# Attention and gating laid inside the input projection of a two-layer encoder trunk

## What was changed

The columns of the input projection are put in another order on the host: queries and keys of C, queries and keys of A (in five slots), the values of both with B's v and u behind them. TensorE does the pieces of mixers C and A between the steps of slots 4 to 8 (the table `inside`: at slot c, before tile t and row block k). The output projection has slots of 4 row blocks by 512 columns, and its first part takes mixer C's rows while A and B are finished. A column of ones beside each head's values gives the sum of the exponentials. Exponentials of C are kept in the place of its bias, and A's bias is made ahead on GpSimd, as is the end of B's layer norm. A slot is evacuated by one engine, not by two. On ScalarE and VectorE the conversion of slot c + 3 stands behind the work of slot c. The diff, cut:

```diff
-COL_AQ, COL_AK, COL_AV = 0, 384, 512
-COL_BU, COL_BV = 640, 896
-COL_CQ, COL_CK, COL_CV = 1152, 1536, 1920
 IN_WIDTH = 2304
...
+COL_CQ, COL_CK, COL_AQ, COL_AK, COL_V, COL_BV, COL_BU = 0, 384, 768, 1152, 1280, 1800, 2056
+VH = HEAD + 1
+V_HEADS = 8
+PROJ = COL_BU + 256
+QK_SLOTS = 5
+HN_STEPS = 8
 PIECES = 4
...
+TURNS = 9
+GROUP_C, GROUP_A, GROUP_B = 0, 1, 2
+OUT_GROUPS = ((0, COL_CQ, 384), (384, COL_AQ, 384), (768, COL_BU, 256))
...
+            def make_bias(l):
+                pool.wait_ge(s["dist_made"], 6)
+                for h in range(AQ):
+                    slope = 2.0 ** (-8.0 * (h + 1) / AQ)
+                    nc.gpsimd.tensor_scalar(S[:, h, :], dist[:, :], -slope, None, ALU.mult).then_inc(s["bias_made"], 1)
+            def make_ones(l):
+                if l > 0:
+                    pool.wait_ge(s["slot_used"], BASE_IN[l])
+                nc.gpsimd.memset(vs[:, :, :, HEAD], 1.0).then_inc(s["ones_made"], 1)
...
+            def normalise_b(l):
+                pool.wait_ge(s["b_var"], l + 1)
+                mean_eps(var_b, var_b, 1.0 / HEAD)
+                power(rs_b, var_b, "b_rs")
+                pool.wait_ge(s["b_rs"], l + 1)
+                flat = proj[:, :, COL_BV:COL_BU]
+                bv = flat.rearrange("p t (g d) -> p t g d", d=HEAD)
+                r4 = rs_b.rearrange("p (t g) -> p t g", t=TILES).unsqueeze(3).broadcast_to([P, TILES, BG, HEAD])
+                nc.gpsimd.tensor_tensor(bv, bv, r4, ALU.mult).then_inc(s["pool_b"], 1)
+                pool.wait_ge(s["pool_b"], 2 * l + 1)
+                nc.gpsimd.tensor_tensor(flat, flat, lng[:, :].unsqueeze(1).broadcast_to([P, TILES, 256]), ALU.mult)\
+                    .then_inc(s["pool_b"], 1)
+                pool.wait_ge(s["pool_b"], 2 * l + 2)
+                nc.gpsimd.tensor_tensor(flat, flat, lnb[:, :].unsqueeze(1).broadcast_to([P, TILES, 256]), ALU.add)\
+                    .then_inc(s["b_normed"], 1)
...
+                square_qk(0)
+                high_to(base + 3)
+                square_qk(1)
+                high_to(base + 4)
+                square_qk(2)
+                high_to(base + 5)
+                warm(ACT.Exp)
+                square_qk(3)
+                act.wait_ge(s["qkg_scaled"], l + 1)
+                qk_copy(2, 0, 2, 2, 1)
+                qk_copy(3, 2, 1, 2, 2).then_inc(s["qkT_a"], 1)
+                if l == 0:
+                    act.wait_ge(s["router_loaded"], LANDING)
+                    nc.scalar.activation(wr_hl[:, :, 0:EXPERTS], wr[:, :].rearrange("p (k e) -> p k e", k=KD), ACT.Copy)\
+                        .then_inc(s["router_high"], 1)
+                high_to(base + 6)
+                exps(0)
+                exps(1)
+                exps(2)
+                square_qk(4)
+                exps(3)
+                exps(4)
+                exps(5)
+                pt_copy(0)
+                high_to(base + 7)
                 pt_copy(2)
+                act.wait_ge(s["ones_made"], l + 1)
+                take_v(5)
+                qk_copy(6, 6, 2, 0, 5).then_inc(s["qkT_a"], 1)
                 pt_copy(4)
...
+                high_to(base + 8)
+                take_v(6)
+                for n in range(CH, CH + AQ):
                     exps(n)
...
+                nc.scalar.activation(esink, esink, ACT.Exp).then_inc(s["esink_ready"], 1)
+                pt_copy(6)
+                high_to(base + 9)
+                take_b(7, COL_BV)
+                pt_copy(8)
+                act.wait_ge(s["o_ready"], 2 * l + 1)
+                square_group(GROUP_C)
                 pt_copy(10)
...
+                take_b(8, COL_BU)
+                first_turned = TURNS * l + 5
                 for t in range(TILES):
...
+                    group_high(GROUP_C, t, cturned_h, ps[:, 2 + t, 0:384], first_turned + t)
+                high_to(base + 10)
+                high_to(base + 11)
+                act.wait_ge(s["o_ready"], 2 * l + 2)
+                square_group(GROUP_A)
+                act.wait_ge(s["b_out"], BG * (l + 1))
+                square_group(GROUP_B)
                 for t in range(TILES):
...
+                    group_high(GROUP_A, t, th[:, 3:6, :], ps[:, 4 + t, 0:384], first_turned + 2 + t)
...
+                take(0)
+                low_to(base + 3)
+                sum_squares(0)
+                take(1)
+                scale_qk(0)
+                sum_squares(1)
+                low_to(base + 4)
+                take(2)
+                scale_qk(1)
+                sum_squares(2)
+                low_to(base + 5)
+                dve.wait_ge(s["param_loaded"], 7 * LANDING * (l + 1))
+                nc.vector.tensor_scalar(qkg[:, 0:4:2], qkg[:, 0:4:2], HEAD ** -0.5, None, ALU.mult)\
+                    .then_inc(s["qkg_scaled"], 1)
+                scale_qk(2)
+                take(3)
+                dve.wait_ge(s["qkg_scaled"], l + 1)
+                qk_copy(4, 3, 2, 3, 3)
+                qk_copy(5, 5, 1, 3, 4).then_inc(s["qkT_d"], 1)
+                sum_squares(3)
+                if l == 0:
+                    dve.wait_ge(s["router_high"], 1)
+                    nc.vector.tensor_tensor(wr_hl[:, :, EXPERTS:], wr[:, :].rearrange("p (k e) -> p k e", k=KD),
+                                            wr_hl[:, :, 0:EXPERTS].bitcast(F32), ALU.subtract)\
+                        .then_inc(s["router_split"], 1)
+                score(0)
+                score(1)
+                score(2)
+                minus_max(0, 3)
+                low_to(base + 6)
+                take(4)
+                score(3)
+                score(4)
+                score(5)
+                minus_max(3, 6)
+                scale_qk(3)
+                sum_squares(4)
+                low_to(base + 7)
                 pt_copy(1)
...
+                scale_qk(4)
+                pt_copy(3)
+                qk_copy(7, 8, 1, 0, 6)
+                qk_copy(7, 9, 1, 1, 6, 256).then_inc(s["qkT_d"], 1)
+                low_to(base + 8)
+                for n in range(6, 10):
+                    score(n)
+                    if n == 8:
+                        pt_copy(5)
+                minus_max(6, 10)
+                score(10)
+                score(11)
+                minus_max(10, 12)
+                low_to(base + 9)
+                pt_copy(7)
+                weigh(0, COL_CQ)
+                dve.wait_ge(s["evac_a"], 4 * l + 3)
                 m4 = mean_b.rearrange("p (t g) -> p t g", t=TILES)
                 link("b_chain", nc.vector.tensor_reduce(m4, bv, AX_X, ALU.add))
                 link("b_chain", nc.vector.tensor_scalar(mean_b, mean_b, 1.0 / HEAD, None, ALU.mult))
                 link("b_chain", nc.vector.tensor_tensor(bv, bv, m4.unsqueeze(3).broadcast_to([P, TILES, BG, HEAD]),
                                                         ALU.subtract))
+                pt_copy(9)
+                norm_group(GROUP_C)
                 link("b_chain", nc.vector.tensor_tensor(centred, bv, bv, ALU.mult))
                 nc.vector.tensor_reduce(var_b.rearrange("p (t g) -> p t g", t=TILES), centred, AX_X, ALU.add)\
                     .then_inc(s["b_var"], 1)
...
+                pt_copy(11)
+                first_turned = TURNS * l + 5
+                for t in range(TILES):
+                    group_low(t, cturned_h, cturned_l, ps[:, 2 + t, 0:384], first_turned + t)
+                weigh(CH, COL_AQ)
+                low_to(base + 10)
+                low_to(base + 11)
                 dve.wait_ge(s["b_psum"], l + 1)
+                dve.wait_ge(s["evac_a"], 4 * l + 4)
                 for g in range(BG):
                     u = proj[:, :, COL_BU + g * HEAD:COL_BU + (g + 1) * HEAD]
...
+                    nc.vector.scalar_tensor_tensor(u, ps[:, 6, :].rearrange("p (t c) -> p t c", t=TILES)[:, :, g * HEAD:(g + 1) * HEAD],
                                                    bs[:, g:g + 1], u, ALU.add, ALU.mult).then_inc(s["b_out"], 1)
...
+                norm_group(GROUP_A)
                 for t in range(TILES):
...
+                    group_low(t, th[:, 3:6, :], tl[:, 3:6, :], ps[:, 4 + t, 0:384], first_turned + 2 + t)
+                norm_group(GROUP_B)
+                dve.wait_ge(s["turned_high"], first_turned + 4)
+                nc.vector.tensor_tensor(tl[:, 6:8, :], ps[:, 7, :].rearrange("p (k n) -> p k n", k=2),
+                                        th[:, 6:8, :].bitcast(F32), ALU.subtract).then_inc(s["turned_ready"], 1)
+                low_to(after + 4)
...
+                piece(0, 0)
+                piece(0, 1)
+                piece_low(0, 0)
+                piece_low(0, 1)
+                piece(1, 0)
+                piece(1, 1)
+                piece_low(1, 0)
+                piece_low(1, 1)
+                low_to(after + 5)
...
+            def out_part(j, c, t, ks):
+                for k in ks:
+                    xh, xl = (cturned_h, cturned_l) if k < 3 else (th, tl)
+                    rows = slice(t * P, (t + 1) * P)
```

(246 more changed lines are left out.)

472 lines of the change are left out of this document (179 added, 293 removed).

## What the kernel has to compute

```python
for l in range(DEPTH):                       # DEPTH = 2
    h = rms_norm(x, g_mix[l])
    proj = jnp.matmul(h, w_in[l])            # 1024 -> 2304
    aq, ak, av, bu, bv, cq, ck, cv = jnp.split(proj, IN_SPLITS, axis=-1)
    o_a = mixer_a(aq, ak, av, qn_a[l], kn_a[l], sinks_a[l])   # 6 query heads, 2 key heads of 64, window of 128
    o_b = mixer_b(bu, bv, ln_b_g[l], ln_b_b[l], w_s[l], b_s[l])   # gelu, layer norm, masked 128x128 mixing
    o_c = mixer_c(cq, ck, cv, qn_c[l], kn_c[l], rel_bias_c[l])    # 6 heads of 64, own + 8 previous chunks
    mix = jnp.concatenate([rms_norm(o_a, ...), rms_norm(o_b, ...), rms_norm(o_c, ...)], axis=-1)
    x = x + jnp.matmul(mix, w_out[l])        # 1024 -> 1024
    h = rms_norm(x, g_ffn[l])
    x = x + (swiglu(h, ...) if l % 2 == 0 else moe(h, ...))

# in both attention mixers q and k are rms_norm'ed per head of 64; then
s = q @ k.T * 64 ** -0.5 + bias              # A: -slope * distance, C: relative bias; masked by chunk
m = max(s)                                   # A: also over the head's learned sink
p = exp(s - m) / (sum(exp(s - m)) + (exp(sink - m) if A else 0))
o = p @ v
```

## Where the time went without the edit

| what | value |
|---|---|
| median of 3 runs | 1481.55 us |
| the profiled execution: its time | 1483.15 us |
| its span in the profile | 1481.1 us |
| PE busy (matmul) | 1433.1 us, 97% of the span |
| DVE busy | 1137.0 us, 77% |
| ACT busy | 937.1 us, 63% |
| POOL busy | 95.4 us, 6% |
| mean granted TensorE clock | 0.982 of full speed |
| DMA | 423.64 MB, 286 GB/s on average |

### Profiler output for the unedited kernel

The page is one execution under the profiler, slowest core; times in us unless marked ns, Lnnn a source line. Parts: engine busy times, 40 slices in busy tenths (PEclk is TensorE's granted clock), DMA queues, the critical chain, the costliest instruction groups (busy, mean ns, idle before and its releaser), DMA issues.

```text
span 1481.1 us, 20277 instructions
## 1 busy us (share of the span) xinstructions
PE 1433.1 (97%) x7586; PEld 1219.0 (82%) x7586; DVE 1137.0 (77%) x932; ACT 937.1 (63%) x839; POOL 95.4 (6%) x137
## 2 busy tenths in 40 slices
PE   7989999999987999999999999999999999998998
PEld 6979999989886888888888888888888888887886
DVE  6665644456766988898898898888889888888785
ACT  5453533345545777777777677767777777776673
POOL 3120000001113800000000000000000000000000
PEclk9989999999988999999999999999999999999999
DMA  9415554554322999999889899998988989899893
GB/s 381 178 39 207 178 192 171 188 180 159 114 75 94 387 363 344 375 339 364 334 351 367 311 373 365 339 377 336 367 325 360 368 327 396 325 348 360 295 362 127
DMA packets 59495, 423.64 MB, mean 286 GB/s; under 512 B 6817, under 2 KB 6817, under 8 KB 8625
## 3 DMA queue, kind: packets, MB, share of 16 engines
q1 hardware_dynamic: 57856, 416.83, 74.3%
q0 software_dynamic: 1584, 6.08, 1.2%
HBM read 421.84 MB, written 1.05 MB: 286 GB/s over the span
## 4 chain that ended last, share of the span: by engine, by line
PE 94%; DVE 2%; ACT 1%; issue 1%; DMA 0%; POOL 0%; DVEq 0%; SPq 0%; ACTq 0%
PE ps L1307 29%; PE ps L1309 29%; PE ps L1308 29%; PE ps L1591 2%; PE ps L1557 1%; PE ps L1391 1%; PE ps L1378 1%; PE ps L1567 0%; PE ps L1317 0%; PE ps L1615 0%; ACT work L584 0%; PE ps L1438 0%; DVE turned_l L861 0%; PE ps L1616 0%; PE ps L1370 0%
## 5 line engine op out<-in xcount | busy, mean ns | idle before, releaser
L1213 DVE TENSOR_TENSOR low<-raw,high 128x2048 fp32r<-128x2048 f32 x309 | 702.4, 2289 | 127.7 <-ACT high L774 126.4
L774 ACT ACTIVATE high<-raw 128x2048 fp32r<-128x2048 f32 x310 | 595.0, 1919 | 188.0 <-PE ps L1309 152.9
L1307 PE MATMUL ps<-high,item_h 128*128 128x512 f32 x904 | 361.6, 400 | 5.5 <-issue 5.5
L1309 PE MATMUL ps<-high,item_l 128*128 128x512 f32 x904 | 357.9, 396 | 0.0
L1308 PE MATMUL ps<-low,item_h 128*128 128x512 f32 x840 | 332.4, 396 | 0.0
L1307 PE MATMUL ps<-high,part_h 128*128 128x512 f32 x528 | 209.2, 396 | 0.8 <-DVE part_l L1118 0.8
L1309 PE MATMUL ps<-high,part_l 128*128 128x512 f32 x528 | 208.6, 395 | 0.0
L1308 PE MATMUL ps<-low,part_h 128*128 128x512 f32 x528 | 208.5, 395 | 0.0
L1307 PEld LDWEIGHTS ps<-high,item_h 128*128 128x128 f32 x904 | 171.0, 189 | 44.1 <-issue 6.1
L1309 PEld LDWEIGHTS ps<-high,item_l 128*128 128x128 f32 x904 | 170.6, 189 | 40.3
L1308 PEld LDWEIGHTS ps<-low,item_h 128*128 128x128 f32 x840 | 158.8, 189 | 36.0
(11 more groups left out here) (211 smaller groups left out, 1481.0 us busy)
## 6 DMA issues: line engine op xcount, KB each, us to landing
raw<-in_w_down_e SPq DMA_DIRECT2D x112, 1024.0 KB, 5.0
raw<-in_w_gate_e SPq DMA_DIRECT2D x104, 1024.0 KB, 4.9
raw<-in_w_up_e SPq DMA_DIRECT2D x104, 1024.0 KB, 4.9
raw<-in_w_in SPq DMA_DIRECT2D x18, 1024.0 KB, 7.0
raw<-in_w_gate_d SPq DMA_DIRECT2D x11, 1024.0 KB, 4.9
raw<-in_w_up_d SPq DMA_DIRECT2D x11, 1024.0 KB, 4.9
raw<-in_w_down_d SPq DMA_DIRECT2D x11, 1024.0 KB, 4.9
raw<-in_w_out SPq DMA_DIRECT2D x8, 1024.0 KB, 4.9
```

Source lines behind the costliest of these rows:

```text
L774: nc.scalar.activation(high[:, split_place(j), :], raw_at(j), ACT.Copy)\
L1213: nc.vector.tensor_tensor(low_at(j), raw_at(j), high[:, split_place(j), :].bitcast(F32), ALU.subtract)\
L1307: nc.tensor.matmul(out_, xh, wh, start=start, stop=False)
L1309: return nc.tensor.matmul(out_, xl, wh, start=False, stop=stop)
```

## Expected

TensorE was taken to bound the kernel, partly by work and partly by waits. A ceiling of about 44 us for both layers, less waits, was put at 4 to 20 us; taking 11 gave 1470 us, range 1453 to 1485.

## On the chip

New time over old: 1.0103, so slower.

The changed kernel takes 1495.93 us, the median of 4 runs (1495.47 to 1501.92), beside 1481.56 us for the kernel before on the same chip (median of 4). The ratio is 1.0103, with a 95% interval of 1.0072 to 1.0134: about 14 us slower, where the forecast was 1470 us. The profiled execution has a span of 1493.7 us, before 1481.1 us.

What follows compares the result with a forecast made beforehand.

Steps and rivals of the forecast that it cites:

- The ceiling: TensorE, input projection to router: 96 to 97 us of work at full clock, 22 us per layer under the time spent.
- The sum: Per layer, waits of 11 to 14 us in slots 4 to 8 and 6 to 9 us in the output projection; 2 to 10 us left.
- The places: Where TensorE should wait: inside slots 4 to 8, and in the output projection for B's last slot, group norms and late conversions.
- The clock: TensorE's granted clock, 0.50 in the middle of the mixers before, held up through them; 11 us taken for both layers.
- The way to the other side: VectorE's list longer than counted: each turn a microsecond later over 13 slots, 3 us per layer slower, 1488 us; slower chance 0.17.

## Review

### Why the prediction was wrong

The main cause of the slower time is the order of VectorE's work. In the changed kernel the conversion of a weight slot for later stands ahead of results that TensorE needs now, and itself waits for ScalarE's half of that conversion. TensorE's idle time in layer 1 rose from 8.99 to 17.35 us, over the 2.4 us of busy time that the change saved. With three conversions moved back in VectorE's list, and nothing else changed, the kernel took 1481.32 us instead of 1495.93 us, level with the kernel before (1483.46 us beside it). The forecast had waits of this size in its sum; it failed in what it took them from.

- **The ceiling was too high.** The prediction put TensorE's work per layer at 96 to 97 us at full clock, 22 us under the 118.7 us spent. With the work in VectorE's list, on GpSimd and in the tail put in a better order, TensorE's clock is 1.00 through layer 1 and its busy time there is 103.88 us, so the ceiling was 118.65 - 103.88 = 14.8 us. In the timeline of that kernel the input projection makes 54.9 us of this (forecast 51), the output projection 23.5 us (21.3) and the small matmuls 25.5 us (24). The small matmuls were priced nearly right; the term that was mis-sized is the large ones, priced from stretches in which they run one behind another. Laid in pieces between small groups, the first large matmul behind a group takes 0.20 to 0.22 us to the start of the next, where 0.12 us is usual. It does so 21 times in the layer, which makes 1.9 us. One such place (start us, us, engine, line, what; the starts are 0.20 and then 0.12 us apart):

```profile
371.34 0.50 PE L1472 MATMUL ps<-ident,relb 128*128 128x128 f32 x3
371.59 0.36 PE L1378 MATMUL ps<-high,turned_h 128*128 128x256 f32 x1
371.79 0.28 PE L1379 MATMUL ps<-low,turned_h 128*128 128x256 f32 x1
371.91 0.28 PE L1380 MATMUL ps<-high,turned_l 128*128 128x256 f32 x1
```

In the output projection a matmul of 512 columns comes every 0.23 us and not every 0.222, and the first behind a small group takes 0.31 to 0.34 us.

- **The sum was worked out wrongly.** The forecast put the waits at 11 to 14 us inside the slots and 6 to 9 us in the output projection, 17 to 23 us. Taken from a ceiling of 22 us, that leaves -1 to 5 us per layer; the text said 2 to 10. Of the waits themselves the size was right, at the low end and just under it: 17.35 us in layer 1, 16.58 us in layer 0. With 103.9 us of work, 17.35 us of waits and 3.3 us more for the lower clock layer 1 comes to 124.57 us. Against the 5.5 us that the forecast took off per layer, layer 1 is 11.4 us worse: 7.2 us are the ceiling, 3.5 us the sum (5.5 us in place of 2, the middle of its own terms), 3.3 us the clock, and the waits, 17.35 us where their middle was 20, give 2.6 us back.
- **The places were right.** The forecast named the normalised queries and keys, A's transposes behind a conversion, the scores, C's outputs before A's values, B's last evacuation, and the conversions that stand late. TensorE waited 5.6 us in layer 1 for queries and keys, 0.8 us for scores, 2.3 us for C's outputs and 2.0 us for C's turned group behind B's evacuation; with ScalarE rounding that group before the evacuation, the last of these fell to 0.2 us.
- **The clock wasn't held up.** The forecast counted on full clock through the mixers. It was 0.96 and 0.97 over the two stretches, better than 0.93 and 0.94 before but not 1. Before, it lay at 0.50 in one run of small matmuls; after the change it falls behind some of the long waits, which is worth 3.3 us in layer 1. With three conversions, A's bias and three pieces of work in the tail moved it is 0.99 and 1.00, and the kernel took 1468.73 us.
- **The way to the other side had the engine right and the mechanism wrong.** It was told as VectorE's list being later by a microsecond at each turn, 3 us per layer, 1488 us. The loss is 6 us per layer. The list isn't longer (VectorE is busy 70.77 us, before 78.57 us); it stands still, 19.6 us of layer 1 in front of conversions whose first half ScalarE has not made. A chance of 0.17 for this side was too small for a sum that ended near zero.

### What to carry to other kernels

When independent work is laid between the steps of a bound engine, every helper engine gets a list in which urgent and early work alternate. Put work for later behind the results that the bound engine waits for now, above all where it also depends on a third engine; one line in the wrong place held VectorE for 5.5 us here, for a slot not yet due, and TensorE waited 3.2 us behind it. When a stream of large operations is cut into pieces, price its seams too, and not only the stream and the small pieces; and add the waits up before taking them from the ceiling.

### What the runs showed of the hardware

**A small GpSimd instruction waits out a whole VectorE instruction.** The timelines of GpSimd and of VectorE in layer 1 of the changed kernel:

```profile
351.71 0.20 POOL L457 TENSOR_SCALAR small<-small 128x8 f32<-128x8 f32 x1 [2.65 <-DVE small L974]
355.08 2.17 POOL L457 TENSOR_SCALAR small<-small 128x8 f32<-128x8 f32 x1 [1.41 <-DVE small L974]
...
354.90 2.29 DVE L905 TENSOR_TENSOR low<-raw,high 128x2048 fp32r<-128x2048 f32 x1
```

The same instruction takes 0.20 us alone and 2.17 us when it starts just behind a conversion, and ends when that ends (357.25 and 357.19 us). So a conversion delays the chain from squares to scaled queries on GpSimd too. The Trainium skill, page "SBUF — State Buffer", section "Who interferes with whom", says that a VectorE instruction with two inputs in SBUF and a GpSimd instruction that reads SBUF contend, because the second input comes through the shared read interface, and calls this contention an exclusive lock; this trace agrees, with 2.17 us against 0.20 us. A moved conversion shows it too: with slot 5's conversion put later, the instruction that had run beside it took 0.19 us where it had taken 1.41 us, and the one beside its new place took 2.17 us where it had taken 0.20 us.

**Waits can cost more than their own length.** TensorE's clock was at full speed up to the waits. In layer 1 of the changed kernel the stretches of 4 us with a granted clock under 0.9 begin at 383.5 us, around the wait of 3.16 us, and at 415.5 us, behind the wait of 2.3 us. In layer 0 they follow waits of 4.2 and 3.2 us. Not every wait had this effect: behind one of 2.48 us, up to 365.26 us, the clock stayed at 1.00 in this execution; with only the tail's work moved the 4 us around the end of the same wait had a granted clock of 0.73. In the kernel with all moves no stretch of 4 us in layer 1 is under full clock. The levels are 1.2 and 2.4 GHz (0.50 and 1.00). The Trainium skill, page "TensorE: Matmul & The Clock Gate", Part 1, says that the chip sets this clock by how busy TensorE has been of late; the traces agree: in layer 1 the same matmuls took 3.3 us less busy time once 8.9 us of waits were gone.
